# An RWKV scan whose chained block products put their second half of columns into the other half of partitions

### What does this kernel compute?

```python
def wkv_scan(S0, r, w, k, v, kk, bb, reverse):
    ...
    def step(S, inp):
        rt, wt, kt, vt, kkt, bt = inp
        sk = jnp.einsum('bhij,bhj->bhi', S, kkt)
        S = S * wt[:, :, None, :] - sk[..., None] * bt[:, :, None, :] + vt[..., None] * kt[:, :, None, :]
        return S, jnp.einsum('bhij,bhj->bhi', S, rt)
    S, ys = lax.scan(step, S0, xs, reverse=reverse)

for d in range(2):
    S_c, yc = wkv_scan(S0, r_c, w_c, kd_c, v_c, kk_c, b_c, reverse=(d == 1))
    _, yl = wkv_scan(S_c, r_l, w_l, kd_l, v_l, kk_l, b_l, reverse=(d == 1))
```

### What does the change do?

`one_bank` is replaced in the eight chained steps by `quarters`: direction 0 goes as before from a half of the partitions into the same half, direction 1 into the other half and another bank. So after one step direction 1 lies in the crossed half, after two steps it is back. Operands are kept in both places: `M2X` and `F2X` (crossed copies of the second direction's left factor, made by ScalarE, two instructions of 64x192 for each group), a third column block in `IND` (by ScalarE, in `crossed_eye`) and in `DG` (by VectorE). The reads take two banks at a time. The copy of `FF_` moves from ScalarE to VectorE, the bonus terms (`PT1`) move behind the `Z3` read, `first_b` stands before each `Z1` read, GpSimd copies the values earlier; some buffers change places.

```diff
@@ TensorE
+            def quarters(t, left, right):
+                for q in range(TQ * t, TQ * (t + 1)):
+                    o = slice((q % TQ) * HD, (q % TQ + 1) * HD)
+                    for f in range(2):
+                        for r in range(2):
+                            last = mm(bank(t, 0, f)[half(r if f == 0 else 1 - r), o], left(r, f, q), right(r, f, q),
+                                      start=True, stop=True)
+                return last
+            def of(buf):
+                return lambda r, f, q: buf[half(r), q * P + f * HD:q * P + (f + 1) * HD]
+            def with_second(buf, second):
+                return lambda r, f, q: second[half(r), q] if f else buf[half(r), q * P:q * P + HD]
+            def crossed(buf):
+                return lambda r, f, q: buf[half(r), q, 2 * f]
-                    one_bank(t, 0, 0, ND, MD).then_inc(s_pp[t], 1)
+                    quarters(t, of(ND), of(MD)).then_inc(s_pp[t], 1)
-                    one_bank(t, 0, 1, M2, IND).then_inc(s_pp[t], 1)
+                    quarters(t, of(M2), crossed(IND)).then_inc(s_pp[t], 1)
-                    one_bank(t, 0, 0, M2, DD).then_inc(s_pp[t], 1)
+                    pe.wait_ge(s_va[t], e_act.after(n, "M2X"))
+                    quarters(t, with_second(M2, M2X), of(DD)).then_inc(s_pp[t], 1)
-                    one_bank(t, 0, 1, M2, DD).then_inc(s_pp[t], 1)
+                    quarters(t, of(M2), of(DD)).then_inc(s_pp[t], 1)
...
-                    pe.wait_ge(s_va[t], e_act.after(n, "F"))
-                    one_bank(t, 0, 0, FT_, FF_).then_inc(s_pp[t], 1)
+                    pe.wait_ge(s_vd[t], e_dve.after(n, "F"))
+                    pe.wait_ge(s_va[t], e_act.after(n, "DG"))
+                    quarters(t, of(FT_), of(FF_)).then_inc(s_pp[t], 1)
...
-                    one_bank(t, 0, 1, F2, DG).then_inc(s_pp[t], 1)
+                    pe.wait_ge(s_vd[t], e_dve.after(n, "DGX"))
+                    quarters(t, of(F2), crossed(DG)).then_inc(s_pp[t], 1)
...
@@ ScalarE
+            def crossed_eye(t, n):
+                act.wait_ge(s_po[t], e_pool.after(n, "IND"))
+                for r in range(2):
+                    ins = A(IND[half(1 - r), qs(t), 2], IND[half(r), qs(t), 1], ACT.Copy)
+                ins.then_inc(s_va[t], 1)
...
-                    flat_out(M2, t, 0, 0).then_inc(s_va[t], 1)
+                    out(M2, t, 0).then_inc(s_va[t], 1)
+                for t in range(NT):
+                    act.wait_ge(s_va[t], e_act.after(n, "M2"))
+                    for r in range(2):
+                        ins = A(M2X[half(1 - r), qs(t)], cols4(M2)[half(r), qs(t), 1], ACT.Copy)
+                    ins.then_inc(s_va[t], 1)
...
-                    act.wait_ge(s_pp[t], e_pe.after(n, "F"))
-                    out(FF_, t, 1).then_inc(s_va[t], 1)
@@ VectorE
-                    V.tensor_tensor(part(DD, t), flat(t, 0, 0), part(IND, t), ALU.add).then_inc(s_vd[t], 1)
+                    V.tensor_tensor(cols4(DD)[:, qs(t)], outs(t, 0), IND[:, qs(t), CROSSED], ALU.add).then_inc(s_vd[t], 1)
...
+                for t in range(NT):
+                    dve.wait_ge(s_pp[t], e_pe.after(n, "F"))
+                    V.tensor_copy(cols4(FF_)[:, qs(t)], outs(t, 1)).then_inc(s_vd[t], 1)
+                for t in range(NT):
+                    dve.wait_ge(s_va[t], e_act.after(n, "DG"))
+                    for r in range(2):
+                        ins = V.tensor_copy(DG[half(1 - r), qs(t), 2], DG[half(r), qs(t), 1])
+                    ins.then_inc(s_vd[t], 1)
```

More of the change, by code:

```diff
@@ L479, in build @@
         KH, BH, VC = unit(4), unit(5), unit(6)
-        MD, ND, IND, M2, DD, FT_, FF_ = [unit(7 + i) for i in range(7)]
+        MD, ND = unit(7), unit(8)
+        M2, DD, FT_, FF_ = [unit(10 + i) for i in range(4)]
+        IND = CBF[:, UNIT:UNIT + 3 * RT * HD].rearrange("p (q f e) -> p q f e", q=RT, f=3)
         MOGG = unit(14, 2).rearrange("p (q f x e) -> p q f x e", q=RT, f=2, x=2)
-        F2, DG, ZZ, ARK, UU1, VT1, KHT, BHT = [unit(16 + i) for i in range(8)]
-        MST, ARB_A = unit(24), unit(25)
+        F2 = unit(16)
+        ARK, UU1, VT1, KHT, BHT = [unit(19 + i) for i in range(5)]
+        MST, ARB_A = unit(24), unit(9)
         ARB = [ARB_A, SIL[:, :, :].rearrange("p a b -> p (a b)")[:, 0:UNIT]]
-        FI, GS_, AK = M2, FT_, FF_
+        DG = AWF[:, 3 * UNIT:3 * UNIT + 3 * RT * HD].rearrange("p (q f e) -> p q f e", q=RT, f=3)
+        F2X = AWF[:, 5 * UNIT - RT * HD:5 * UNIT].rearrange("p (q e) -> p q e", q=RT)
+        M2X = DG[:, :, 2]
+        NATURAL, CROSSED = slice(0, 2), slice(0, 3, 2)
+        FI, GS_, AK, ZZ = M2, FT_, FF_, DD
         def kr4(n):
@@ L523, in build @@
         PE_LAT = PE_EV[:11] + ["YS"] + PE_EV[11:] + ["Y"]
-        DVE_EV = ["AK", "R1", "R2", "DD", "GG", "Z1", "Z2", "Z3", "STA", "ST"]
+        DVE_EV = ["AK", "R1", "R2", "DD", "GG", "F", "DGX", "Z1", "Z2", "Z3", "STA", "ST"]
         DVE_LAT = DVE_EV[:5] + ["YS"] + DVE_EV[5:] + ["Y"]
@@ L529, in build @@
         e_dve = Events([DVE_LAT if lat else DVE_EV for lat in is_lat])
-        e_act = Events([["M2", "VT1", "KHT", "GS", "BHT", "FT", "DG", "F", "F2", "UU1"]] * NCH)
+        e_act = Events([["IX", "M2", "M2X", "VT1", "KHT", "GS", "BHT", "FT", "DG", "F2", "F2X", "UU1"]] * NCH)
         e_first = Events([["B0", "A0"]] * NCH)
@@ L533, in build @@
         e_exp = Events([["E12", "E3"]] * NCH)
-        e_pool = Events([["KR", "BH", "KH", "VC", "IND"]] * NCH)
+        e_pool = Events([["KR", "BH", "KH", "VC", "IND"] if n % CH == 0 else ["KR", "VC", "BH", "KH", "IND"] for n in range(NCH)])
         s_mix = sem("mixer_weights_loaded")
@@ L811, in rwkv_scan_pe @@
                     pe.wait_ge(s_vd[t], e_dve.after(n, "Z1"))
-                    one_bank(t, 0, 0, F2, ZZ).then_inc(s_pp[t], 1)
+                    pe.wait_ge(s_va[t], e_act.after(n, "F2X"))
+                    quarters(t, with_second(F2, F2X), of(ZZ)).then_inc(s_pp[t], 1)
                 for t in range(NT):
                     pe.wait_ge(s_vd[t], e_dve.after(n, "Z2"))
-                    one_bank(t, 0, 1, F2, ZZ).then_inc(s_pp[t], 1)
+                    quarters(t, of(F2), of(ZZ)).then_inc(s_pp[t], 1)
                 for t in range(NT):
@@ L972, in rwkv_scan_act @@
                 return
+            for t in range(NT):
+                crossed_eye(t, n0)
             for n in range(n0, n0 + CH):
@@ L998, in rwkv_scan_act @@
                     A(cols4(FT_)[:, qs(t)], outs_beside(t, 0)[:, :, :, 0], ACT.Copy).then_inc(s_va[t], 1)
-                    A(cols4(DG)[:, qs(t)], outs_beside(t, 0)[:, :, :, 1], ACT.Copy).then_inc(s_va[t], 1)
-                for t in range(NT):
-                    act.wait_ge(s_pp[t], e_pe.after(n, "F"))
-                    out(FF_, t, 1).then_inc(s_va[t], 1)
+                    A(DG[:, qs(t), NATURAL], outs_beside(t, 0)[:, :, :, 1], ACT.Copy).then_inc(s_va[t], 1)
                 for t in range(NT):
                     act.wait_ge(s_pp[t], e_pe.after(n, "F2"))
-                    flat_out(F2, t, 0, 0).then_inc(s_va[t], 1)
+                    out(F2, t, 0).then_inc(s_va[t], 1)
+                for t in range(NT):
+                    act.wait_ge(s_va[t], e_act.after(n, "F2"))
+                    for r in range(2):
+                        ins = A(F2X[half(1 - r), qs(t)], cols4(F2)[half(r), qs(t), 1], ACT.Copy)
+                    ins.then_inc(s_va[t], 1)
                 for t in range(NT):
@@ L1008, in rwkv_scan_act @@
                     out(UU1, t, 0).then_inc(s_va[t], 1)
+                if more:
+                    for t in range(NT):
+                        crossed_eye(t, n + 1)
         def rwkv_act(act, A, link, ph):
@@ L1119, in rwkv_scan_dve @@
                     dve.wait_ge(s_pp[t], e_pe.after(n, "R1"))
-                    V.tensor_tensor(part(DD, t), flat(t, 0, 1), part(IND, t), ALU.add).then_inc(s_vd[t], 1)
+                    V.tensor_tensor(cols4(DD)[:, qs(t)], outs(t, 0), IND[:, qs(t), NATURAL], ALU.add).then_inc(s_vd[t], 1)
                 for t in range(NT):
                     dve.wait_ge(s_pp[t], e_pe.after(n, "R2"))
-                    V.tensor_tensor(part(DD, t), flat(t, 0, 0), part(IND, t), ALU.add).then_inc(s_vd[t], 1)
+                    V.tensor_tensor(cols4(DD)[:, qs(t)], outs(t, 0), IND[:, qs(t), CROSSED], ALU.add).then_inc(s_vd[t], 1)
                 for t in range(NT):
                     dve.wait_ge(s_pp[t], e_pe.after(n, "R3"))
-                    V.tensor_tensor(part(DD, t), flat(t, 0, 1), part(IND, t), ALU.add).then_inc(s_vd[t], 1)
+                    V.tensor_tensor(cols4(DD)[:, qs(t)], outs(t, 0), IND[:, qs(t), NATURAL], ALU.add).then_inc(s_vd[t], 1)
                     dve.wait_ge(s_pp[t], e_pe.after(n, "GV"))
@@ L1130, in rwkv_scan_dve @@
                                     cols4(GS_)[:, qs(t)], ALU.add).then_inc(s_vd[t], 1)
[L1131 to L1137, removed]
                 if lat:
@@ L1146, in rwkv_scan_dve @@
                         ins.then_inc(s_vd[t], 1)
```

(39 more changed lines are left out.)

### What does the profiler show before the change?

How to read it: one execution, slowest core, us unless ns; L and a number is a source line. 1 busy time by engine, 2 the same in 40 slices (tenths; PEclk the granted TensorE clock), 3 DMA queues, 4 the chain that set the end, 5 groups by cost and what they waited for, 6 DMA issues and landing times.

```text
span 2915.4 us, 59958 instructions
## 1 busy us (share of the span) xinstructions
PE 2805.7 (96%) x26036; PEld 2595.8 (89%) x26036; DVE 2039.7 (70%) x3598; ACT 610.2 (21%) x1359; POOL 291.7 (10%) x502
## 2 busy tenths in 40 slices
PE   7999998999989999999999999999999999999998
PEld 4888886887878999998899999978899999968998
DVE  6777635545655898896689889726479889854764
ACT  2000004433333002002320020024231031032201
POOL 0011002413520010010001100000000100000000
PEclk9999999999999999999999999999999999999999
DMA  7557313012006786785268868533467867722452
GB/s 297 175 182 240 126 47 112 3 59 89 18 15 205 236 296 214 252 294 190 81 216 280 276 215 276 189 117 102 146 227 257 295 202 260 262 73 90 160 181 95
DMA packets 387493, 514.19 MB, mean 176 GB/s; under 512 B 14032, under 2 KB 344976, under 8 KB 386208
## 3 DMA queue, kind: packets, MB, share of 16 engines
q1 hardware_dynamic: 347632, 366.56, 38.7%
q0 software_dynamic: 39456, 143.67, 13.9%
q10 hardware_dynamic: 144, 0.13, 0.0%
HBM read 509.28 MB, written 1.05 MB: 175 GB/s over the span
## 4 chain that ended last, share of the span: by engine, by line
PE 88%; DVE 5%; ACT 3%; DMA 2%; issue 1%; SPq 0%; DVEq 0%; ACTq 0%
PE PS L2754 40%; PE PS L2814 21%; PE PS L668 6%; PE PS L865 4%; PE PS L699 4%; PE PS L1848 2%; PE PS L1759 1%; PE PS L2826 1%; PE PS L688 1%; PE PS L1562 1%; PE PS L1468 1%; PE PS L750 1%; PE PS L2692 1%; PE PS L2667 1%; DMA W<-in_e_w_in 1%
## 5 line engine op out<-in xcount | busy, mean ns | idle before, releaser
L2754 PE MATMUL PS<-X,W 128*128 128x128 f32 x3360 | 410.2, 275 | 3.4 <-ACT JUNK L2941 3.4
L2754 PEld LDWEIGHTS PS<-X,W 128*128 128x128 f32 x3360 | 391.9, 192 | 4.7 <-ACT JUNK L2941 4.7
L2814 PE MATMUL PS<-ARENA,W 128*128 128x128 f32 (+1 forms) x2816 | 362.1, 288 | 2.0 <-DVE ARENA L3134 1.6
L2814 PEld LDWEIGHTS PS<-ARENA,W 128*128 128x128 f32 x2816 | 346.4, 192 | 11.8 <-DVE ARENA L3134 2.0
L3058 DVE SCALAR_TENSOR_TENSOR ADAW<-ADAW,CB 128x1024 f32<-128x1024 f32 x280 | 332.6, 1220 | 0.6
L2639 POOL DMA_DIRECT2D ADAW<-in_ada_rows x272 | 144.4, 532 | 1800.5 <-DVE ADAW L3058 1466.4
L2754 PE MATMUL PS<-Y,W 128*128 128x128 f32 (+2 forms) x2096 | 310.0, 301 | 2.8 <-DVE Y L3367 1.8
L2754 PEld LDWEIGHTS PS<-Y,W 128*128 128x128 f32 x2096 | 283.9, 191 | 18.1 <-issue 1.8
L2754 PE MATMUL PS<-Y,ARENA 128*128 128x128 f32 (+2 forms) x1632 | 216.1, 286 | 0.0
L2754 PEld LDWEIGHTS PS<-Y,ARENA 128*128 128x128 f32 x1632 | 202.8, 191 | 4.5
L3105 DVE TENSOR_TENSOR ARENA<-W 128x1024 f32<-128x1024 f32 (+1 forms) x120 | 159.3, 1328 | 13.1 <-DMA W<-in_ffn_in 3.3
(11 more groups left out here) (505 smaller groups left out, 4233.6 us busy)
## 6 DMA issues: line engine op xcount, KB each, us to landing
ADAW<-in_ada_rows POOLq DMA_DIRECT2D x272, 512.0 KB, 5.0
W<-in_ffn_w_gu SPq DMA_DIRECT2D x88, 1024.0 KB, 7.6
W<-in_ffn_in SPq DMA_DIRECT2D x88, 1024.0 KB, 7.0
W<-in_ffn_w_down SPq DMA_DIRECT2D x32, 1408.0 KB, 9.2
W<-in_ffn_out SPq DMA_DIRECT2D x32, 1408.0 KB, 9.3
W<-in_even_w_in SPq DMA_DIRECT2D x40, 512.0 KB, 4.7
W<-in_e_w_in SPq DMA_DIRECT2D x16, 512.0 KB, 4.5
W<-in_e_w_in SPq DMA_DIRECT2D x8, 1024.0 KB, 7.4
```

What stands on the lines that cost most here:

```text
L2754: last = mm(block_bank(b, q, half), w[left][:, k, q * P:(q + 1) * P], yb[right][:, k], start=(k == 0 and p not in (2, 5)), stop=(k == 3), ...
L2814: last = mm(block_bank(b, 0, half), w[left][:, k], hb[right][:, k], start=(k == 0 and p not in (2, 5)), stop=(k == PAIRS - 1), skip_group_ ...
```

### How long did it take before?

| | |
|---|---|
| median of 3 runs | 2918.96 us (2918.16 to 2921.04) |
| the profiled execution's own time | 2917.2 us |
| its span | 2915.4 us |
| granted TensorE clock, mean | 0.991 |
| PE busy | 2805.7 us (96%) |
| DVE busy | 2039.7 us (70%) |
| ACT busy | 610.2 us (21%) |
| POOL busy | 291.7 us (10%) |
| chain that ended last: PE, DVE, ACT | 88%, 5%, 3% |
| chain, line 699 (`one_bank`) | 4% |

### What was expected?

TensorE was taken to pace most of a scan chunk. Half of a 36 us bound, 18 us, plus 4 us (F copy) and 4.5 us (bonus terms), less 3 us (ScalarE copies), gave about 23 us: 2896 us, range 2884 to 2909 us.

### Did it help?

Run time stayed within half a per cent, up by 0.16%.

| | before | after |
|---|---|---|
| median | 2921.49 us (22 runs) | 2924.98 us (22 runs) |
| ratio | | 1.0016 (95%: 1.0009 to 1.0022) |
| profiled execution, its span | 2917.2, 2915.4 us | 2930.3, 2928.5 us |
| granted TensorE clock, whole span | 0.991 | 0.986 |
| PE, DVE, ACT busy | 2805.7, 2039.7, 610.2 us | 2784.2, 2069.3, 634.6 us |

2896 us were forecast; the change costs 0.16%. The scan's lengths are worked out from the timeline: for the context 635.81 - 529.08 us before and 640.39 - 533.32 us after, for the latents 868.78 - 736.20 and 876.59 - 742.60 us. TensorE is busy 21.5 us less over the whole span, and the two scans together are 1.8 us longer.

What follows compares the result with a forecast made beforehand.

Steps and rivals of the forecast that it cites:

- 128 groups of products: Eight chained steps, two groups each, in eight chunks: each group 0.28 us shorter on four quadrants, 36 us as upper bound.
- reckoning of products against reads: Chained steps: shorter groups no longer cover the PSUM reads, so half of the 36 us bound arrives, 18 us.
- the strongest way to a slower kernel: Twelve ScalarE copies per chunk on the path, 35 us, plus four VectorE copies: about 2928 us; chance of slower 0.04.
- The copy of F to VectorE: Moved from ScalarE, for which TensorE waited 0.96 us, to idle VectorE: saves about 0.5 us in eight chunks, 4 us.
- The bonus terms off the chain: Moved to where VectorE waits for the state: saves about 1.5 us in three chunks, 4.5 us.
- ScalarE's crossed copies: Twelve half-height copies per chunk on ScalarE have slack but delay the transposes' reads: 3 us against the gain.
- A step limited by its reads: Chained step of two groups: 0.50 us group, 0.56 us VectorE add, some 0.25 us start and end: 1.3 us.

### Why was the prediction wrong?

The change was forecast to save 23 us, 2896 us; it cost 3.5 us (2921.49 to 2924.98).

**The main cause: two waits that the sum put at nothing, 15.3 us of TensorE's time in the two scans, took back what the shorter products gave.** The forecast said that TensorE paces the scan; that 128 groups of products would each be 0.28 us shorter, 36 us in all; and that only the reads out of PSUM would keep half of it from arriving, which left 18 us. The groups did get that short (24 weight loads in 0.48 us for 0.78). This table has where TensorE's time went in the two scans, in single traces, for the kernel before, the change, and three kernels made from the change: GpSimd made to wait until VectorE's new copies are done; that and the products issued so that two quadrants are in use at a time; and GpSimd waiting and the chained products read as bf16, one weight load and one matmul instead of two. The shortest waits are left out, so the rows sum to some 2 us less than the length.

| us in both scans | before | the change | GpSimd waits | two quadrants | bf16 |
|---|---|---|---|---|---|
| TensorE busy | 216.2 | 189.2 | 187.3 | 195.2 | 163.2 |
| waits for the new copies on VectorE | 0 | 11.5 | 0 | 0 | 1.5 |
| other waits for VectorE and ScalarE | 13.9 | 26.9 | 25.9 | 20.3 | 42.9 |
| stops for which no wait is shown ("issue") | 7.3 | 11.1 | 18.1 | 13.8 | 1.3 |
| length of both scans | 239.3 | 241.1 | 233.4 | 231.6 | 210.8 |
| kernel, median | 2921.49 | 2924.98 | 2919.62 | 2915.14 | 2900.09 |

The forecast's reckoning of products against reads came out nearly: TensorE was busy 27.1 us less and waited 12.9 us more for the reads and other work, 14.1 us net for the 18 us forecast, and 16.9 us net where GpSimd waits. **The failed step was to let nothing but the reads stand against the shorter products.** In the change 11.5 us of waits for the four new copies and 3.8 us more of stops ate the 14.1 us.

**The copies.** In the forecast's sum they have no term; they stood only in the strongest way to a slower kernel, beside the masks and adds. Their size does not matter. They are shut out by GpSimd: a copy takes 284 ns alone and up to 3,654 ns where GpSimd has instructions in hand, and the four of them lay on the path for about 4.5 us in each of the first three latent chunks. With GpSimd made to wait until they are done, all take 284 to 291 ns, the scans together shrink from 241.1 to 233.4 us and the kernel from 2924.98 to 2919.62 us. With copies of a single column the kernel took 2925.82 us and a copy still up to 3,492 ns. The Trainium skill, "SBUF — State Buffer", section "Who interferes with whom", counts copies among the VectorE instructions that can take the ports shared with GpSimd, and says that whoever issues first has them for a whole instruction while the other is blocked. The traces agree that one is blocked, with 284 ns alone and 3,654 ns beside GpSimd, but here it was for longer than one instruction: a copy begun at 763.96 us ended at 767.61 us, just behind the last of six GpSimd instructions (767.47 us).

**The stops are the delivery of TensorE's instructions.** Taking the copies away gained 5.4 us and not the 11.5 us of their waits, for the stops rose to 18.1 us. The instructions come in blocks of 16,384 bytes, about 127 pairs of weight load and matmul. In the context scan no block followed the one before in less than 3.3 us, in the kernel before or after, and all 95 stops of 0.2 us or more in the scans of the seven traces (before, the change and five kernels made from it) end 2.17 to 2.84 us after a block's transfer began. A middle context chunk of the kernel before has about 880 pairs, 6.9 blocks, in 26.4 us: 3.8 us for each block. The change makes the products faster without making them fewer, so a stretch that would use up a block in less than 3.3 us ends in a stop. With the bf16 products the stops fell to 1.3 us and the kernel to 2900.09 us. That the stops are gone there is measured; how much of the 19.5 us against the kernel in which GpSimd only waits they gave by themselves, and how much the still shorter groups, was not tried. PE's busy share of the whole page, 96%, does not tell whether the engine or the delivery of its instructions sets the pace; the rows that wait for "issue" do, and the kernel before already had 6.5 us of them in the scan of the latents and 0.8 us in that of the context.

**The terms beside.**

- The copy of F to VectorE, 4 us: half right. In the context TensorE waited 3.3 us in four chunks for ScalarE's copy before, and 1.3 us for VectorE's after: 2 us. In the latents there was no such wait to save.
- The bonus terms off the chain, 4.5 us: wrong. With GpSimd ordered as above the kernel took 2917.70 us with them put back on the chain and 2919.62 us with them in their new place, the same within the intervals. What fills the place was not shown.
- ScalarE's crossed copies, 3 us against: possibly more. In the chain after the change those of M2 alone have 2.0% of 355 us, 7 us; what the kernel gains without them was not tried.
- A step limited by its reads at about 1.3 us: right where nothing stands between. In the last context chunk three steps follow at 1.25 us each, for 1.57 us before. Where the stops were taken away, waits for VectorE and ScalarE grew to 42.9 us.

The 1.8 us by which the scans are longer are within what single traces differ by (104.0 and 107.6 us for the same work in the context's scan of two kernels), and the rest of the 3.5 us lies outside the scans. The clock may have a part in it: right behind the context's scan the same 80 matmuls took 17.50 us before, at a granted clock of 1.00, and 19.19 us after, at a mean of 0.90. What else makes the rest longer stays open.

### What carries over to other kernels?

Where an engine is fed by many small instructions, count them: pairs in a stage, divided by the stage's time, against the closest spacing of the instruction queue's packets. If the stage is near that rate (here 127 pairs in 3.8 us at a least spacing of 3.3 us), a faster form of the same instructions gives back part of its gain in stops (here 10.8 us of 28.9, with the copies out of the way); with fewer instructions the stops went. And a new copy within SBUF on VectorE is to be priced by what GpSimd does at that moment, not by its size; order the two before counting on a gap.

### What did the runs show of the hardware?

- Where it runs fast, TensorE stops after 126 to 128 pairs of weight load and matmul, or after a multiple of that: stops of up to 1.7 us where GpSimd waits for the copies and of 2.1 us in the kernel before, some of them between two products of one group, for which the profile shows no wait. Each ends 2.17 to 2.84 us after the instruction queue began a packet. The Trainium skill, "Runtime: NRT & Kernel Launch", section "Instruction fetch mechanics", has the blocks of 16 KiB with 256 instructions, with which the counts agree, but calls the cost of crossing a boundary mostly hidden; here TensorE stood 18.1 us in 233.4 us of scan where GpSimd waits for the copies, and the measurement decides.
- Slower products at the same count were free in such a stretch: with 0.60 to 0.64 us of weight loads a group for 0.44 to 0.48 us TensorE was busy 7.9 us longer, its stops and reads shrank by 9.9 us, and the kernel was no slower.
- The granted clock was lower in the context's scan where TensorE was busy a smaller part of it: 1.00 before (busy 92%), 0.94 after the change (80%), 0.85 in the fastest kernel (78%). These are means of stretches at the two levels, 1.2 and 2.4 GHz. The kernel with the lowest clock in the scans was the fastest.
